# Modulation in TensorE's four column groups, two-pass normalisations and a regrouped context start in a two-layer attention and PEER kernel

**Profile.** The page is one execution under the profiler, slowest core; times in us unless marked ns, Lnnn a source line. Parts: engine busy times, 40 slices in busy tenths (PEclk is TensorE's granted clock), DMA queues, the critical chain, the costliest instruction groups (busy, mean ns, idle before and its releaser), DMA issues. The chain is left out here.

```text
span 4739.3 us, 37297 instructions
## 1 busy us (share of the span) xinstructions
PE 3032.2 (64%) x11572; PEld 1326.7 (28%) x11572; DVE 2882.0 (61%) x6937; ACT 822.8 (17%) x1929; POOL 2857.4 (60%) x2575
## 2 busy tenths in 40 slices
PE   6865975696668665555755556565878555554555
PEld 4454632442234221111411213453434110110111
DVE  1368885776589744556656533486669755655551
ACT  2313321152011001001211102321311100100100
POOL 0014775577777755777577661045666777777774
PEclk8987986898789887767877787777889876767678
DMA  6536999999999999999999994278999999999997
GB/s 197 179 123 207 377 339 341 349 341 368 372 350 395 375 363 331 372 363 357 334 372 370 348 362 157 80 256 319 352 386 370 346 367 354 373 367 363 366 367 272
DMA packets 573836, 1537.73 MB, mean 324 GB/s; under 512 B 86623, under 2 KB 238873, under 8 KB 573625
## 3 DMA queue, kind: packets, MB, share of 16 engines
q0 software_dynamic: 369568, 1345.63, 75.9%
q1 hardware_dynamic: 204072, 189.72, 12.4%
HBM read 1532.97 MB, written 2.20 MB: 324 GB/s over the span
## 5 line engine op out<-in xcount | busy, mean ns | idle before, releaser
L1238 PE MATMUL PS<-arena,spread 128*32 128x512 f32 x5120 | 1640.8, 784 | 1063.6 <-DMA arena<-in_peer_v_dram,turned_i 997.9
L1603 DVE CUSTOM_DVE_ANT_0 arena<-arena,H2V 128x1024 f32<-128x1024 f32 x1280 | 1536.5, 1222 | 951.5 <-DMA arena<-in_peer_u_dram,lists 897.7
L626 POOL DMA_INDIRECT arena<-in_peer_u_dram,lists x1280 | 1422.1, 1111 | 1034.6 <-DVE lists L1589 544.3
L640 POOL DMA_INDIRECT arena<-in_peer_v_dram,turned_i x1280 | 1428.0, 1116 | 819.5 <-PE PS L1238 434.0
L1238 PEld LDWEIGHTS PS<-arena,spread 128*32 128x32 f32 x5120 | 327.2, 128 | 2191.4 <-issue 2158.8
L1188 PE MATMUL PS<-hTl,arena 128*128 128x128 f32 (+2 forms) x1280 | 249.7, 356 | 50.3 <-DMA arena<-in_peer_w_q_dram 41.8
L982 PE MATMUL PS<-arena,cond 128*2 128x256 f32 x768 | 197.8, 419 | 93.7 <-DMA arena<-in_b_mod_dram 67.9
L665 ACT ACTIVATE arena<-PS 128x256 f32<-128x256 f32 (+4 forms) x230 | 111.1, 483 | 802.5 <-PE PS L1188 349.4
L1188 PEld LDWEIGHTS PS<-hTl,arena 128*128 128x128 f32 x1280 | 197.4, 207 | 93.9 <-DMA arena<-in_peer_w_q_dram 45.3
L1012 PE MATMUL PS<-arena 128*128 128x256 f32 x784 | 190.7, 401 | 14.8 <-DMA arena<-in_w_in_dram 6.9
L665 ACT ACTIVATE spread<-turned_w 32x16 f32<-32x16 f32 x320 | 72.0, 225 | 733.7 <-issue 373.3
(11 more groups left out here) (169 smaller groups left out, 2877.4 us busy)
## 6 DMA issues: line engine op xcount, KB each, us to landing
arena<-in_w_mod_dram SPq DMA_DIRECT2D x48, 1024.0 KB, 6.1
arena<-in_peer_w_q_dram SPq DMA_DIRECT2D x48, 1024.0 KB
arena<-in_w_in_dram SPq DMA_DIRECT2D x26, 1024.0 KB, 5.5
arena<-in_w_out_dram SPq DMA_DIRECT2D x24, 1024.0 KB, 5.3
arena<-in_peer_u_dram,lists POOLq DMA_INDIRECT x1280
arena<-in_peer_v_dram,turned_i POOLq DMA_INDIRECT x1280
arena<-modd SPq DMA_DIRECT2D x21, 512.0 KB
arena<-in_w_in_dram SPq DMA_DIRECT2D x40, 256.0 KB, 4.9
```

The lines of the kernel that those rows point to most:

```text
L626: pool.indirect_dma_start(uring[:, k % UR, :], None, a["peer_u"], bass.IndirectOffsetOnAxis(ap=idx[:, column:column + 1], axis=0)).then_in ...
L640: pool.indirect_dma_start(vring[:, slot, :], None, a["peer_v"], bass.IndirectOffsetOnAxis(ap=turned_i[:, pair % TKS, i:i + 1], axis=0)).th ...
L1238: mm = pe.matmul(PS[WIN * c:WIN * (c + 1), j, :], spread[:, i * WIN:(i + 1) * WIN], vring[:, slot, j * 512:(j + 1) * 512], start=(pair % P ...
L1603: dve.tensor_tensor_reduce(uring[:, k % UR, :], uring[:, k % UR, :], x, 1.0, 0.0, ALU.mult, ALU.add, actv[:, col:col + 1]).then_inc(S["g_u ...
```

**Starting point.**

- time, median of 3 runs: 4734.95 us (4724.22 to 4749.52)
- profiled execution, its own time: 4741.34 us
- span of its trace: 4739.3 us
- PE busy: 3032.2 us, 64%
- DVE busy: 2882.0 us, 61%
- ACT busy: 822.8 us, 17%
- POOL busy: 2857.4 us, 60%
- DMA, mean over the span: 324 GB/s, 1537.73 MB
- row fetches of `u` and `v`: 1280 of each, 1422.1 and 1428.0 us on POOL

**Task.**

```python
def modulation(cond, w_mod, b_mod):              # w_mod (1024, 6144); cond is c or c_ctx
    return jnp.split(jax.nn.silu(cond) @ w_mod + b_mod, 6, axis=-1)

for l in range(2):
    sh1, sc1, g1, sh2, sc2, g2 = modulation(c, w_mod[l], b_mod[l])     # and the same of c_ctx
    p = (layer_norm(x) * (1 + sc1) + sh1) @ w_in[l]                    # latents and context
    o = attention(q, k, v)                  # 8 heads, 2 key heads; latents see all 768 keys, context its own 256
    y = concat([o, chunk_gmlp(p), conformer_conv(p)]) @ w_out[l]       # the convolution has 31 taps
    x = layer_norm(ALPHA * x + g1 * y, ln1_g[l], ln1_b[l])
    h = layer_norm(x) * (1 + sc2) + sh2
    # PEER: per token and head two top-16 of 128 keys, then the top-16 of the 256 sums
    f = sum over 8 heads x 16 experts of gate * gelu(u_tab[e] . h) * v_tab[e]
    x = layer_norm(ALPHA * x + g2 * f, ln2_g[l], ln2_b[l])
```

**Patch.**

- The modulation takes a chunk of `w_mod` of the same 1 MB as 1024 columns by a quarter of the contraction. Each of four column groups of TensorE takes 256 of these columns, and four chunks accumulate in one bank; results lie on partitions 0, 32, 64 and 96 (two rows each). Additions of the bias are four per four chunks.
- Shift and scale are turned on TensorE straight from those rows; only the later four parts go to DRAM.
- The list of stages changes: K runs beside the first M, L beside I, the last M beside C. The latents are loaded after the turned columns are there. The context blocks share one load of the rows of F, which stay until both have left.
- A normalisation with gain and bias is (x - mean) * gain, then * rstd + bias; for the modulated input the gain is 1 + scale, added once after its load.
- Buffers, banks and the number of slots ahead of the loop (`PRE`) change with it.

```diff
-PRE = [6, 6]
+PRE = [5, 3]
-FRONT = [[("M", 0, (0, MFIRST)), ("L", 0, ()), ("I", 0, (4, 5)), (("D", 0, (4, 5)), ("M", 0, (MFIRST, BMC)), ("T", 0, (4, 5))),
-          ("C", 0, (4, 5)), ("K", 0, ()), ("F", 0, (0, 1))],
+FRONT = [[(("K", 0, ()), ("M", 0, (0, 2 * MG))), (("L", 0, ()), ("I", 0, (4, 5))), (("D", 0, (4, 5)), ("M", 0, (2 * MG, 5 * MG)), ("T", 0, (4, 5))),
+          (("C", 0, (4, 5)), ("M", 0, (5 * MG, 6 * MG))), ("F", 0, (0, 1))],
...
+def leaves(layer, g):
+
+    p = (g - LAG) // PH - 1
+    if layer == 0 and g == PH + LAG + 3:
+        return 0
+    if g % PH != LAG or p < (1 if layer == 0 else 0):
+        return None
+    return p
...
 # tensor engine, modulation
-                        for k in range(KD):
-                            mm = pe.matmul(PS[0:2, bank0 + c % 2, 0:BW], cond[:, :, k], w[:, k, :], start=(k == 0), stop=(k == KD - 1))
+                        for k in range(2):
+                            for q in range(4):
+                                mm = pe.matmul(PS[streams(q), bank0 + g % 2, 0:BW], cond[:, :, 2 * part + k], w[:, k, q * BW:(q + 1) * BW],
+                                               start=(part == 0 and k == 0), stop=(part == MG - 1 and k == 1), skip_group_check=True)
...
 # tensor engine, small weights
+                for q in range(4):
+                    for g in range(2):
+                        for k in range(2):
+                            at = 2 * (2 * g + k)
+                            tr = pe.transpose(columns[:, q, at:at + 2], modst[streams(q), g, k * P:(k + 1) * P], ident[streams(q), streams(q)])
+                tr.then_inc(S["lw_tr"], 1)
...
-                pe.wait_ge(*S.of(s, "mc_ld", 32))
-                pe.transpose(PS[:, 5, 0:4 * KD], modr[0:4 * KD, :], ident[0:4 * KD, 0:4 * KD]).then_inc(S["lw_tr"], 1)
...
 # vector engine, modulation
+                        for q in range(4):
+                            ins = dve.tensor_tensor(modst[streams(q), at, :], PS[streams(q), bank0 + g % 2, 0:BW], (bias1 if s.layer else bias0)[streams(q), at, :], ALU.add)
...
 # sync engine, loads ahead of layer 0's loop
-            for c in range(f0.chunks()):
-                chunk(f0, c)
+            for c in range(m2.chunks()):
+                chunk(m2, c)
             for c in range(2):
                 chunk(g0, c)
             store_mod(m1)
-            sp.wait_ge(*S.of(c0, "c_pe", 2))
-            sp.wait_ge(*S.of(d0, "at_pv", d0.gives["at_pv"]))
             mixer_rows(f0)
+            for c in range(f0.chunks()):
+                chunk(f0, c)
+            store_mod(m2)
...
 # gpsimd
-            pool.dma_start(X[:, NLAT:NB, :], a["ctx"][0].rearrange("(b p) d -> p b d", p=P)).then_inc(s_load0, 16)
+            pool.dma_start(X[:, NLAT:NB, :], a["ctx"][0].rearrange("(b p) d -> p b d", p=P)).then_inc(s_loadc, 16)
+            pool.wait_ge(S["lw_ev"], 1)
...
 # vector engine, normalisations (the same at the input of the experts and at the end of a layer)
-                    ch(normalise(X[:, t, :], X[:, t, :], t))
-                    ch(dve.tensor_tensor(X[:, t, :], X[:, t, :], frow(s, 1), ALU.mult))
-                    ch(dve.tensor_tensor(X[:, t, :], X[:, t, :], frow(s, 2), ALU.add))
+                    ch(dve.scalar_tensor_tensor(X[:, t, :], X[:, t, :], mv[:, t, 0:1], frow(s, 1), ALU.subtract, ALU.mult))
+                    ch(dve.scalar_tensor_tensor(X[:, t, :], X[:, t, :], rstd[:, t:t + 1], frow(s, 2), ALU.mult, ALU.add))
...
             def mixer_rows(s):
 
-                earlier(sp, s, "at_pv", "ph_h", "c_pe", "i_tu")
+                if s.front and s.context:
+                    earlier(sp, s, "i_tu", "i_mm")
+                else:
+                    earlier(sp, s, "at_pv", "ph_h", "c_pe", "i_tu")
```

More of the change, by code:

```diff
@@ L140, in __init__ @@
         if kind == "F":
-            g = {"fo_mm": OUTC * n, "fo_ev": OUTC * n, "f_stat": 2 * n, "f_root": 2 * n, "ph_h": n, "ph_tr": n, "ph_hev": 2 * n, "f_rows": 80}
+            g = {"fo_mm": OUTC * n, "fo_ev": OUTC * n, "f_stat": 2 * n, "f_root": 2 * n, "ph_h": n, "ph_tr": n, "ph_hev": 2 * n}
+            self.context = layer == 0 and members[0] < NCTX
+            self.loads = not self.context or members[0] == 0
+            g["f_rows"] = 80 if self.loads else 0
         if kind == "G":
@@ L345, in frow @@
         def frow(s, i):
-            if s.front and s.layer == 0:
+            if s.context:
                 return lrows[:, i, :] if i < 4 else row4
@@ L350, in attention_rows, with conv @@
         def attention_rows(s):
-            if s.front and s.layer == 0:
-                return probs0, probsT0
+            if s.members[0] >= NLAT:
+                return (probs0, probsT0) if s.front else (probs1, probsT1)
             return carve(arena, V_RING if s.front else ROWS_AT, ARENA, [3, TOK], [2, TOK])
[L356 to L360, removed]
+        def conv(s):
+            return conv4 if s.n == NLAT else conv2
         def cin_at(t):
@@ L450, in used @@
                     return S.of(s, "i_mm", (c + 1) * s.n)
-                return S.of(s, "m_ev" if s.layer else "m_mm", c + 1)
+                return S.of(s, "m_mm", c + 1)
             def chunk(s, c):
@@ L460, in chunk @@
                 if s.kind == "M":
[L461 to L466, removed]
+                    g, part = divmod(s.c0 + c, MG)
+                    w = a["w_mod"][s.layer][:, g * D:(g + 1) * D].rearrange("(p k) n -> p k n", p=P)
+                    flat_dst = dst.rearrange("p k n -> p (k n)").rearrange("p (k n) -> p k n", k=2)
+                    sp.dma_start(flat_dst, w[:, 2 * part:2 * part + 2, :]).then_inc(ready, 16)
                     return
@@ L489, in small_weights @@
                 l = s.layer
+                ws, rows, bsr = raw0 if s.front else raw1
                 for dst, src in ((rows[0:TAPS, :], a["conv_w_dw"][l]), (rows[TAPS:TAPS + 1, :], a["conv_b_dw"][l:l + 1, :]),
@@ L496, in small_weights, with bias_rows @@
                     row(dst, src, S["lw_ld"])
[L498 to L502, removed]
-            def store_mod(s):
[L505 to L511, removed]
+            def bias_rows(s):
+                if s.layer:
+                    earlier(sp, s, "ph_h", "q_s")
+                b = a["b_mod"][s.layer].rearrange("(g q n) -> q g n", g=MODS, q=4)
+                for q in range(4):
+                    sp.dma_start((bias1 if s.layer else bias0)[streams(q), :, :], b[q].partition_broadcast(2)).then_inc(S["b_ld"], 16)
+            def store_mod(s):
+                sp.wait_ge(*S.of(s, "m_ev", s.gives["m_ev"]))
+                lo, hi = s.stored[0], s.stored[-1] + 1
+                to = modd[s.layer].rearrange("s (g q n) -> q s g n", g=MODS, q=4)
+                for q in range(4):
+                    sp.dma_start(to[q][:, lo:hi, :], modst[streams(q), lo:hi, :]).then_inc(S["m_st"], 16)
                 sp.wait_ge(*S.of(s, "m_st", s.gives["m_st"]))
             def mixer_rows(s):
-                earlier(sp, s, "at_pv", "ph_h", "c_pe", "i_tu")
+                if s.front and s.context:
+                    earlier(sp, s, "i_tu", "i_mm")
+                else:
+                    earlier(sp, s, "at_pv", "ph_h", "c_pe", "i_tu")
                 stream = int(block_at(s.layer, s.members[0]) >= NLAT)
@@ L587, in _ @@
                             if s.members[0] == (0 if layer else 2):
-                                earlier(sp, s, "c_pe")
+                                earlier(sp, s, "c_pe", "ph_h")
                                 last_rows(layer)
-                            mixer_rows(s)
+                            if s.loads:
+                                mixer_rows(s)
                         chunk(s, c)
@@ L677, in small @@
             def small(s):
-                earlier(act, s, "t_end", "c_pe", "i_yg")
+                columns, taps_at, spatial = small_banks(s)
+                yield
+                earlier(act, s, "t_end", "c_pe", "i_yg", "i_he")
                 act.wait_ge(*S.of(s, "lw_tr", 1))
-                copy(cols[:, :], PS[:, 6, 0:GROUPS + 2 * (TAPS + 2)]).then_inc(S["lw_ev"], 1)
+                copy(modc[:, :, :, :, :].rearrange("p q a k s -> p q (a k s)"), columns).then_inc(S["lw_ev"], 1)
+                for _ in range(4):
+                    yield
                 act.wait_ge(*S.of(s, "lw_tr", 2))
-                copy(wsT, PS[:, 7, :].rearrange("p (g n) -> p g n", g=GROUPS)).then_inc(S["lw_ev"], 1)
-                earlier(act, s, "i_he")
+                copy(cols[:, :], taps_at).then_inc(S["lw_ev"], 1)
                 act.wait_ge(*S.of(s, "lw_tr", 3))
-                copy(modc[:, :, :, :].rearrange("p s a k -> p (s a k)"), PS[:, 5, 0:4 * KD]).then_inc(S["lw_ev"], 1)
+                copy(wsT, spatial.rearrange("p (g n) -> p g n", g=GROUPS)).then_inc(S["lw_ev"], 1)
                 yield
@@ L762, in taps @@
             def taps(s):
-                for _ in range(TAP_SLOTS):
+                for _ in range(s.slots):
                     yield
@@ L791, in keyed @@
```

(41 more changed lines are left out.)

147 lines of the change are left out of this document (78 added, 69 removed).

**After the run.** The edit saved 2.8% of the run time.

The changed kernel takes 4598.25 us (median of 10 runs, 4587.99 to 4620.72); the kernel before, timed beside it, takes 4732.84 us (10 runs). The ratio is 0.9724, 95% interval 0.97 to 0.9748: 2.8% or about 135 us faster. The profiled execution took 4594.93 us, its span is 4592.8 us.

A forecast was written before the change was run, and what follows sets the result against it. Row fetches were taken to keep the DMA engines near full, so time is won mainly ahead of the first fetch. The terms 12 + 9 + 38 + 13 + 5 + 8 = 85 us gave 4650 us, 8 times in 10 between 4605 and 4700.

The forecast's parts named there:

- the start sets the end: Ahead of layer 0's first row fetch, none before 329 us: time is won mainly there, by terms of 12, 9, 38 and 13 us.
- the stretch to the input projection: Start of layer 0: less DMA traffic beside the modulation, about 12 us; shift and scale turned on TensorE, about 9 us.
- the context attention: From 106 to 225 us: sixteen modulation chunks take a third of TensorE's 60.6 us beside attention, about 38 us less.
- column groups overlap: Modulation on TensorE: four column groups take a third of the old time; without overlap and with DMA waits, about 4745 us.
- earlier rows and turned keys: Mixer's first addition, which waited 16.4 us for rows, and key turns: about 18 us less, later weight loads taking back 5.
- Two passes instead of three: Normalisations at both layers' entries and the end: two passes of about 1.2 us instead of three, saving 5 us.
- may give the fetches 8 us: Layer 1's modulation: 4 KB pieces and a quarter of the TensorE steps may give the row fetches 8 us.
- keeps its pace: Rest of layer 0 and layer 1: stays fetch-bound at its old pace, the fetches keeping the DMA engines near full.

**Why the prediction was right in direction and too small.**

The forecast was 4650 us, 85 us faster, with 4605 to 4700 us as its range. Measured were 4598 us, about 135 us faster.

**The main cause.** The gain has two large causes of like size and a smaller one, each shown by putting it back as a whole. First, TensorE's time for the modulation ahead of layer 0's loop: with the modulation's matmuls of both layers repeated until a chunk took as long as before (four sets instead of one), the first row fetch came 38 us later and the kernel took 4639.5 us, 41 us more, while layer 0's loop kept its length. Second, the way in which layer 1's modulation ran in the middle of layer 0's loop: with its 1 KB pieces, its bias load and VectorE step per chunk, its columns through DRAM and its TensorE time all put back in layer 1 alone, the loop took 47 us longer and the kernel 4639.2 us, again 41 us more. Third, the columns' way through DRAM and the early load of the latents at the start: put back, they cost 20 us (4618.6 us). That makes 102 of 135 us, if the three are taken to add up, which no run combined; by the ratios to the kernel before, which was timed beside each, they are 24, 43 and 27 us, 94 in all.

**Right: the start sets the end, and by how much.** The prediction summed some 72 us ahead of the first fetch, which moved from 329.4 to 260.3 us, 69 us. Of its parts, the stretch to the input projection gave 27.5 us (75.9 to 48.4 us) where 21 were expected, and the context attention 31 us (92.7 to 61.3 us) where 38 were.

**Right: column groups overlap.** A third of the old time was expected; a chunk took 1.05 us against 3.62 us at the same full clock. In the context attention the mean granted clock, a mixture of 2.4 and 1.2 GHz, was 0.96 before, with TensorE busy 84.8 of 93 us, and 0.76 after, with TensorE busy 48.2 of 61 us, so part of the gain probably went back. With the matmuls only doubled the clock was 0.87 and the first fetch 3 us later.

**Wrong: earlier rows and turned keys, 13 us.** The prediction took 18 us for both and gave 5 back to later loads. VectorE's wait of 16.4 us for its rows before was real, but it hid behind TensorE: from the first to the last output projection matmul 27.5 us passed before (242.0 to 269.5 us) and 27.4 us after (181.2 to 208.6 us). Only the keys gave something: the 3 us won from the end of the attention to that first matmul (16.9 to 13.9 us) are the turns of the keys, which stood there before (4.4 us from the last convolution matmul to the output projection, 1.2 us now).

**Two passes instead of three, 5 us over both layers and the end.** From the last output projection matmul to the first fetch 8 us were won (59.9 to 51.7 us). 3 us of it lie in the four normalisations of that stretch, with two passes of 1.28 us where there were one of 0.81 and two of 1.23 us. The other 5 us are one slot of queries (4.6 us) that now runs after the first list and not ahead of it (five slots instead of six), which the prediction did not count and which no run put back.

**The step that failed: layer 1's modulation, "may give the fetches 8 us".** Put back as a whole it cost 47 us of loop and 41 us of time, five times the 8 us; with 41 in place of 8 the sum would have been 118 us and not 85. It was priced by DMA efficiency and TensorE steps, on the view that the loop is bound by its fetches and keeps its pace. But in the kernel before the fetches did not keep their pace beside it: the stretch moved 355 GB/s instead of the changed kernel's 409, and the loop took 45 us longer (40 against the mean of kernels with an untouched loop). An estimate from these rates: at 409 GB/s the stretch's bytes would have taken 28 us less before (355 GB/s over 212 us) and 36 us less with all put back (348 GB/s over 240 us), the larger part of what the loop lost.

The trace of before held a sign, the waits of VectorE for the modulation's matmuls: 101.4 and 57.2 us over the span, 87 us of it in this stretch, on the engine that also does 1536.5 us of dot products. Which wait slows the fetches is less clear. GpSimd itself waited in that stretch for TensorE's sums of `v` rows (56 us), and TensorE stood ahead of them for the chunks' loads (68 us), once 10 us up to 1672 us, with GpSimd idle for 8 us until the sums behind; for VectorE's dot products GpSimd waited 4 us. So TensorE is at least as likely a place as VectorE. No sum of waits gives the price, though:

| put back in layer 1 | VectorE waited for the matmuls | TensorE waited for the chunks | rate in the stretch | loop |
|---|---|---|---|---|
| the kernel before | 87 us | 68 us | 355 GB/s | +40 us |
| a bias load and a step of VectorE per chunk | 19 us | 72 us | 406 GB/s | +9 us |
| 1 KB pieces | 28 us | 82 us | 381 GB/s | +13 us |
| both | 82 us | 100 us | 373 GB/s | +13 us |
| all, with the columns and TensorE's time | 87 us | 63 us | 348 GB/s | +47 us |

None of the parts alone makes the loss: besides these, the columns through DRAM added 4 us and TensorE's time alone nothing. The last 34 us came with TensorE's time and the columns on top of the pieces and VectorE's steps. My reading, which no run isolates, is that the fetches in flight cover one delay and no longer do when the delays line up. Which pair or triple is enough was not run, so within layer 1's modulation the cause stays open.

On piece size, the Trainium skill, "DMA: Bandwidth & Descriptors", section "Queues, rings and completion order", says that a DMA engine takes turns between its queues one packet at a time, where a packet is a group of descriptors. If the groups made of 1 KB pieces hold fewer bytes, they would get a smaller share beside 4 KB row fetches. The runs don't show this: with 1 KB pieces both fell, the queue of the weights from 129 to 118 GB/s and that of the fetches from 280 to 263 GB/s (381 instead of 409 together), which a higher cost of each small piece would do as well.

**Not foreseen: the gap ahead of layer 1's loop, 28 us.** It splits in the traces into 13 us through fewer slots ahead of the loop, 9 us in attention, and some 6 us in small steps. The 13 us were hardly a gain: with the six slots back the gap was 13 us longer, layer 1's loop 11 us shorter, and the time 4601 us, 3 us more. The 9 us are the clock. The same 176 matmuls of layer 1's attention, in the windows of the kernel before and of the changed one:

```profile
2944.10:2999.70 55.60, 45.61 (x176) 30.27 (x176) 42.24 (x75) 23.63 (x40) 0.00 (x0) 0.66 0.03 9
```

```profile
2827.20:2874.20 47.00, 37.01 (x176) 24.59 (x176) 42.37 (x75) 23.63 (x40) 0.00 (x0) 0.82 0.03 12
```

Six variants of the changed kernel ran it in 47.0 us at 0.82 as well, the three others in 50.2 us at 0.76, 52.9 us at 0.71 and 54.7 us at 0.69, with the same busy VectorE (42 us). So the clock alone, half or full in varying parts, moves this stage by 8 us, and one profile of the kernel before can't say that the diff changed it.

**What stays open.** No run took back about 13 us of the start; the traces place 11 of them in the turns of the keys, the two-pass normalisations and the slot of queries. Nor did one take back what the gap and layer 1's loop won together, 17 to 36 us (1864 us before, 1828 to 1847 us in the ten profiles since), where the clock has a part of some 9 us. The joint load of the context rows is another candidate that was not put back alone. Which part of layer 1's modulation is needed for its 47 us is open as said.

**What to carry to other kernels.**

- When work of another stage is slotted between the steps of a loop, price not its bytes alone. List its waits on every engine that frees the loop's buffers (here TensorE for `v` and VectorE for `u`) as suspects, and look at the rate of the fetches beside it: 355 GB/s against 409 was the sign here, while no sum of waits gave the price.
- Test such a cause by putting all of it back, then parts: parts alone gave 0 to 13 us here, all of it 47.
- A shorter wait ahead of a loop is a gain only if the work was dropped and not moved into the loop; compare the wait and the loop in one sum (here 13 us of gap went with 11 us of loop).
- The parts of one profiled execution belong to its own time and not to the median; print both.

**What the runs showed of the hardware.**

- Matmuls with two weight columns in four column groups: a chunk of 16 records took 1.05 us at full clock, and 3.62 us in one group.
- The context attention was granted a mean clock of 0.76 with one set of modulation matmuls, 0.87 with two and 0.89 with four; with two sets it took 63 us against 61 us, with four 80 us. The same attention of layer 1 took 47.0 to 55.6 us at mean clocks of 0.82 to 0.66.
- With row fetches and 4 KB pieces the DMA engines held 409 GB/s for 180 us (DMA share near 1); with the modulation's weights in 1 KB pieces beside the fetches it was 381 GB/s.
